# The last half in three column pieces, and the final norm's first half on GpSimd and ScalarE

## The diff under test

The second half's last three chunks run in three pieces of 256, 128 and 128 columns instead of two of 256; the sums of the third piece's squares take PSUM bank 4, so the groups turn over four banks instead of five. The first half's final scaling leaves VectorE: GpSimd multiplies by 1/rms and ScalarE by the norm's weight, in an order that `WEIGHED` sets. The stores follow the new pieces.

```diff
             self.eng.wait_ge(sem, value)
 
 
+PIECES = ((512, 256, 6), (768, 128, 7), (896, 128, 4))
+WEIGHED = {(1, 5): (0, 1), (1, 7): (2, 3), (2, 5): (4,), (2, 6): (5,)}
 def step(side):
     next(side, None)
 
...
                 q.wait_ge(s_out[s], 64)
                 reload_x(1536 + s * 512, s)
             for kp in range(4):
-                q.wait_ge(s_dve, DV.at("h", "GFB0", 2 * kp + 1))
+                q.wait_ge(s_act, AC.at("h", "GFB0", 2 * kp + 1))
                 e.dma_start(out=outv[:, 2 * kp:2 * kp + 2, 1024:1536],
                             in_=xs[:, 2 * kp:2 * kp + 2, 0:512]).then_inc(s_out[2], 16)
-            for qr in range(2):
-                t0 = 512 + qr * 256
+            for qr, (t0, n, _) in enumerate(PIECES):
                 for kp in range(4):
                     q.wait_ge(s_dve, DV.at("hq", qr, 2 * kp + 1))
-                    e.dma_start(out=outv[:, 2 * kp:2 * kp + 2, 1024 + t0:1024 + t0 + 256],
-                                in_=xs[:, 2 * kp:2 * kp + 2, t0:t0 + 256]).then_inc(s_out[2], 16)
+                    e.dma_start(out=outv[:, 2 * kp:2 * kp + 2, 1024 + t0:1024 + t0 + n],
+                                in_=xs[:, 2 * kp:2 * kp + 2, t0:t0 + n]).then_inc(s_out[2], 16)
             q.wait_ge(s_out[0], 64)
             q.wait_ge(s_out[1], 64)
-            q.wait_ge(s_out[2], 64 * 3)
+            q.wait_ge(s_out[2], 64 * 4)
 
         def gpsimd_engine(e):
             q = Lean(e)
...
             sums("G3B0")
             sums("G3B1")
             load(len(SLOT_LIST) - SLOT_NO["B", "WO1"] - 4)
+            for kc in range(8):
+                q.wait_ge(s_act, AC.at("r", "GFB0"))
+                e.tensor_tensor(out=xs_ap(kc, 0), in0=xs_ap(kc, 0), in1=r_ap(0),
+                                op=ALU.mult).then_inc(s_gps, GP.did("scaled", kc))
 
         def tensor_engine(t):
             q = Lean(t)
...
 
                 order = down_order(4)[:13]
 
+                BANK.n = 4
+                BANK.next %= 4
                 def quarter_sums(m):
                     q.wait_ge(s_act, AC.at("sq", "GFB1", m))
                     i = SQ.of("GFB1", m)
-                    for qr in range(2):
+                    for t0, n, bank in PIECES:
                         if m == 0:
-                            fixed(6 + qr, None)
-                        ins = ones(bank_ap(6 + qr, 256), sqt[:, i, qr * 256:(qr + 1) * 256], m == 0, False)
+                            fixed(bank, None)
+                        ins = ones(bank_ap(bank, n), sqt[:, i, t0 - 512:t0 - 512 + n], m == 0, False)
                     ins.then_inc(s_mm, MM.did("sum", "GFB1", m))
 
                 for g, (m, s) in enumerate(order):
...
                         if g >= 2 and order[g - 2][1] == 1:
                             quarter_sums(order[g - 2][0])
                     down_group(4, m, s, middle, nothing())
-                work = [(qr, m) for qr in range(2) for m in range(5, 8)]
+                work = [(qr, m) for qr in range(len(PIECES)) for m in range(5, 8)]
 
                 def quarter_sum(qr, m):
+                    _, n, bank = PIECES[qr]
                     q.wait_ge(s_act, AC.at("sqq", qr, m))
-                    ones(bank_ap(6 + qr, 256), sqt[:, SQ.of("q", qr, m), 0:256], False,
+                    ones(bank_ap(bank, n), sqt[:, SQ.of("q", qr, m), 0:n], False,
                          m == 7).then_inc(s_mm, MM.did("sumq", qr, m))
 
-                for n, (qr, m) in enumerate(work):
+                for i, (qr, m) in enumerate(work):
                     k = weights(4, f"DN2_{m}")
                     b, before = BANK.take(("dnq", qr, m), (DV, ("xq", qr, m)))
                     emptied(before)
+                    t0, n, _ = PIECES[qr]
                     for j in range(NJ):
-                        ins = t.matmul(bank_ap(b, 256), ring[:, k % RING_SLOTS, j * 128:(j + 1) * 128],
-                                       a_ap(j, 1)[:, qr * 256:(qr + 1) * 256], start=(j == 0), stop=(j == NJ - 1))
+                        ins = t.matmul(bank_ap(b, n), ring[:, k % RING_SLOTS, j * 128:(j + 1) * 128],
+                                       a_ap(j, 1)[:, t0 - 512:t0 - 512 + n], start=(j == 0), stop=(j == NJ - 1))
                     ins.then_inc(s_mm, MM.did("dnq", qr, m))
-                    if n == 0:
+                    if i == 0:
                         sum_rest("GFB0")
                     else:
-                        quarter_sum(*work[n - 1])
+                        quarter_sum(*work[i - 1])
                 quarter_sum(*work[-1])
 
             def halo_in():
...
                         square(xs_ap(m, 1), "GFB1", m, (MM, ("sum", "GFB1", m)))
 
                 def scale_quarter(qr):
-                    ra = rtmp[:, 512 + qr * 256:512 + (qr + 1) * 256]
+                    t0, n, bank = PIECES[qr]
+                    ra = rtmp[:, t0:t0 + n]
                     q.wait_ge(s_mm, MM.at("sumq", qr, 7))
-                    e.activation(out=ra, in_=bank_ap(6 + qr, 256), func=AF.Ln, scale=1.0 / D,
+                    e.activation(out=ra, in_=bank_ap(bank, n), func=AF.Ln, scale=1.0 / D,
                                  bias=epst[:, 0:1]).then_inc(s_act, AC.did("lnq", qr))
...
 
-                for n, (qr, m) in enumerate((qr, m) for qr in range(2) for m in range(5, 8)):
-                    i, before = SQ.take(("q", qr, m), (MM, ("sumq", qr, m)))
-                    emptied(before)
-                    q.wait_ge(s_dve, DV.at("xq", qr, m))
-                    t0 = 512 + qr * 256
-                    e.activation(out=sqt[:, i, 0:256], in_=xs[:, m, t0:t0 + 256],
-                                 func=AF.Square).then_inc(s_act, AC.did("sqq", qr, m))
-                    if n == 0:
-                        scale("GFB0")
-                    if n == 3:
-                        scale_quarter(0)
-                scale_quarter(1)
+                def weigh(kc):
+                    q.wait_ge(s_cst, 16)
+                    q.wait_ge(s_gps, GP.at("scaled", kc))
+                    e.activation(out=xs_ap(kc, 0), in_=xs_ap(kc, 0), func=AF.Copy,
+                                 scale=cvt[:, C_GF + kc:C_GF + kc + 1]).then_inc(s_act, AC.did("h", "GFB0", kc))
+                for qr, (t0, n, _) in enumerate(PIECES):
+                    for m in range(5, 8):
+                        i, before = SQ.take(("q", qr, m), (MM, ("sumq", qr, m)))
+                        emptied(before)
+                        q.wait_ge(s_dve, DV.at("xq", qr, m))
+                        e.activation(out=sqt[:, i, 0:n], in_=xs[:, m, t0:t0 + n],
+                                     func=AF.Square).then_inc(s_act, AC.did("sqq", qr, m))
+                        if m == 5:
+                            if qr == 0:
+                                scale("GFB0")
+                            else:
+                                scale_quarter(qr - 1)
+                        for kc in WEIGHED.get((qr, m), ()):
+                            weigh(kc)
+                scale_quarter(len(PIECES) - 1)
+                weigh(6)
+                weigh(7)
 
             def values_in(blk, work, full):
 
...
                     evict(p, m, s)
                     step(side)
 
-            def last_down(first_half):
+            def last_down():
                 order = down_order(4)[:13]
...
 
-                def evict_quarter(qr, m):
-                    t0 = 512 + qr * 256
+                def evict_piece(qr, m):
+                    t0, n, _ = PIECES[qr]
                     q.wait_ge(s_mm, MM.at("dnq", qr, m))
-                    e.scalar_tensor_tensor(out=xs[:, m, t0:t0 + 256], in0=bank_ap(BANK.of("dnq", qr, m), 256), scalar=0.5,
-                                           in1=xs[:, m, t0:t0 + 256], op0=ALU.mult,
+                    e.scalar_tensor_tensor(out=xs[:, m, t0:t0 + n], in0=bank_ap(BANK.of("dnq", qr, m), n), scalar=0.5,
+                                           in1=xs[:, m, t0:t0 + n], op0=ALU.mult,
                                            op1=ALU.add).then_inc(s_dve, DV.did("xq", qr, m))
 
-                def apply_quarter(qr, k0):
-                    t0 = 512 + qr * 256
+                def apply_piece(qr, chunks):
+                    t0, n, _ = PIECES[qr]
                     q.wait_ge(s_act, AC.at("rq", qr))
-                    for kc in (k0, k0 + 1):
-                        e.scalar_tensor_tensor(out=xs[:, kc, t0:t0 + 256], in0=xs[:, kc, t0:t0 + 256],
-                                               scalar=cvt[:, C_GF + kc:C_GF + kc + 1], in1=rtmp[:, t0:t0 + 256],
+                    for kc in chunks:
+                        e.scalar_tensor_tensor(out=xs[:, kc, t0:t0 + n], in0=xs[:, kc, t0:t0 + n],
+                                               scalar=cvt[:, C_GF + kc:C_GF + kc + 1], in1=rtmp[:, t0:t0 + n],
                                                op0=ALU.mult, op1=ALU.mult).then_inc(s_dve, DV.did("hq", qr, kc))
 
-                evict_quarter(0, 5)
-                step(first_half)
```

(29 more changed lines are left out.)

## The computation

```python
def rmsnorm(x, g):
    return x * lax.rsqrt(jnp.mean(x * x, axis=-1, keepdims=True) + EPS) * g

def swiglu(x, w_gate, w_up, w_down):
    return (jax.nn.silu(x @ w_gate) * (x @ w_up)) @ w_down      # 1024 -> 2816 -> 1024
...
    x = x + 0.5 * swiglu(rmsnorm(x, ffn1_norm), ...)
    x = x + merged @ w_out        # merged: gated pooling branch and gated attention branch
    x = x + 0.5 * swiglu(rmsnorm(x, ffn2_norm), ...)            # ends with the last down projection
    return rmsnorm(x, final_norm)                               # the last norm
```

## Baseline

| | us |
|---|---|
| timed runs before | 1496.25, 1793.31, 1800.26 (median 1793.31) |
| profiled execution, own time | 1496.65 |
| its span (slowest core, core 7) | 1495.1 |
| spans of the eight cores | 1491.8 to 1495.1 |
| busy: PE, DVE, ACT, POOL | 1470.1, 597.3, 452.5, 102.4 |
| share of PE in the chain that ended last | 95% |

### One profiled run, no edit

One profiled execution on the slowest core, in us unless ns is written; L12 is line 12 of the kernel. 1 busy time (PEld: TensorE's weight loads), 2 busy tenths in 40 slices (PEclk: granted clock), 3 DMA queues, 4 the chain that ended last, 5 costly groups with the idle time before them and its releaser, 6 DMA issues.

```text
span 1495.1 us, 20463 instructions; the slowest of 8 cores (1491.8 to 1495.1 us)
## 1 busy us (share of the span) xinstructions
PE 1470.1 (98%) x7672; PEld 680.1 (45%) x7672; DVE 597.3 (40%) x956; ACT 452.5 (30%) x683; POOL 102.4 (7%) x162
## 2 busy tenths in 40 slices
PE   7999999999999999999999999999999999999997
PEld 4444444444444444444444444444444444444445
DVE  2435546122537665322335321124627656221125
ACT  4223112211347634223122211112357534111112
POOL 1000000001000004000000000000000014000000
PEclk9999999999999999999999999999999999999999
DMA  8972346998640443633365893244530642533323
GB/s 168 185 155 47 59 85 104 191 172 141 107 92 2 77 94 92 114 77 67 57 126 90 184 222 58 50 78 79 85 67 2 111 87 48 94 67 63 63 50 113
DMA packets 33200, 142.88 MB, mean 96 GB/s; under 512 B 2896, under 2 KB 5328, under 8 KB 22736
## 3 DMA queue, kind: packets, MB, share of 16 engines
q0 software_dynamic: 18720, 115.09, 44.4%
q1 hardware_dynamic: 14384, 26.48, 5.6%
HBM read 248.25 MB, written 8.39 MB: 172 GB/s over the span
## 4 chain that ended last, share of the span: by engine, by line
PE 95%; DVE 2%; DMA 2%; issue 1%; ACT 1%; SPq 0%; DVEq 0%; POOL 0%; ACTq 0%; POOLq 0%
PE ps L657 45%; PE ps L673 21%; PE ps L539 11%; PE ps L775 7%; PE ps L838 4%; PE ps L821 2%; PE ps L797 2%; DMA xs<-xT 1%; PE ps L543 1%; PE ps L720 1%; DMA ring<-wst 1%; PE ps L621 0%; DVE hs L1233 0%; PE ps L736 0%; DVE areg L1233 0%
## 5 line engine op out<-in xcount | busy, mean ns | idle before, releaser
L657 PE MATMUL ps<-hs,ring 128*128 128x512 bf16 x3104 | 672.5, 379 | 0.3
L657 PEld LDWEIGHTS ps<-hs,ring 128*128 128x128 bf16 x3104 | 303.4, 98 | 367.1 <-issue 2.2
L673 PE MATMUL ps<-areg,ring 128*128 128x512 bf16 x1518 | 330.2, 379 | 0.0
L1340 DVE TENSOR_TENSOR areg<-ftmp,ps 128x512 bf16<-128x512 f32 x154 | 105.7, 688 | 404.3 <-PE ps L657 387.1
L673 PEld LDWEIGHTS ps<-areg,ring 128*128 128x128 bf16 x1518 | 148.6, 98 | 178.0
L1043 ACT ACTIVATE ftmp<-ps 128x512 f32<-128x512 f32 x154 | 92.0, 598 | 396.8 <-PE ps L657 396.8
L474 POOL DMA_DIRECT2D ring<-wst x122 | 64.7, 532 | 1277.8 <-PE ps L657 622.0
L969 ACT ACTIVATE sqt<-xs 128x512 bf16<-128x512 f32 x89 | 56.0, 631 | 261.6 <-DVE xs L1363 173.8
L539 PE MATMUL ps<-areg,ring 128*128 128x512 bf16 (+1 forms) x544 | 117.0, 367 | 0.0
L1363 DVE SCALAR_TENSOR_TENSOR xs<-ps,xs 128x512 f32<-128x512 f32 x53 | 36.6, 691 | 124.1 <-PE ps L673 124.1
L775 PE MATMUL ps<-hs,ring 128*128 128x512 bf16 x384 | 83.9, 379 | 0.0
(11 more groups left out here) (107 smaller groups left out, 889.8 us busy)
## 6 DMA issues: line engine op xcount, KB each, us to landing
ring<-wst POOLq DMA_DIRECT2D x80, 1024.0 KB, 10.6
ring<-wst POOLq DMA_DIRECT2D x40, 704.0 KB, 6.6
xs<-xT SPq DMA_DIRECT2D x3, 2048.0 KB, 24.2
outT<-xs SPq DMA_DIRECT2D x12, 512.0 KB, 24.5
areg<-xT SPq DMA_DIRECT2D x3, 1536.0 KB, 9.6
xs<-xT SPq DMA_DIRECT2D x8, 512.0 KB, 9.1
ring<-wst POOLq DMA_DIRECT2D x8, 256.0 KB, 7.9
outT<-xs SPq DMA_DIRECT2D x8, 256.0 KB, 2.4
```

The source lines that it names most:

```text
L657: ins = t.matmul(bank_ap(b), ring[:, k % RING_SLOTS, base + kc * 128:base + (kc + 1) * 128], hs[:, kc, cols], start=(kc == 0), stop=(kc == 7))
L673: ins = t.matmul(bank_ap(b), ring[:, sl, j * 128:(j + 1) * 128], a_ap(j, s), start=(j == 0), stop=(j == NJ - 1))
L1340: e.tensor_tensor(out=a_ap(j, s), in0=ftmp[:, TMP.of("silu", p, j, s), :], in1=bank_ap(BANK.of("up", p, j, s)), op=ALU.mult).then_inc(s_dv ...
```

## Expected

TensorE bounds until 1485.95 us; +5.7 us puts its end near 1491.5, the last weighting comes at about 1495, then 7.6 us of transfers and about 2 us landing: span about 1504.5, time 1505 us, range 1497 to 1513.

## On the chip

Run time went up by 0.72%.

The changed kernel takes 1508.67 us (median of seven runs) against 1497.93 us for the kernel before (also seven runs); the ratio is 1.0072 with a 95% interval of 1.0062 to 1.0082, so some 10.8 us slower. Two of the three executions listed ahead belong to a slower state, as does one of the changed kernel (1810.27 us), in which the cores of one die had a granted clock near 0.81; such executions are left out of every ratio here.

What follows compares the result with a forecast made beforehand.

Steps and rivals of the forecast that it cites:

- 1505 us, some 9 us slower: Whole kernel: 1505 us against 1496.25 us for the lowest run before, range 1497 to 1513 us.
- a change within 2%: Whole kernel: time within 2% of before, chance 0.96; faster by over 2% 0.01, slower by over 2% 0.03.
- A 128-column group needs 22 weight loads of 98 ns, 2.2 us: Last down projection, TensorE: three groups of 2.4 us become six of 2.2 us, about +5.7 us.
- TensorE ends near 1491.5 us: Last down projection: TensorE's end moves from 1485.95 us to near 1491.5 us through slower groups.
- GpSimd's 1.3 us: Final norm, first half: GpSimd takes 1.3 us for one 128x512 operation.
- The first half's last store stands ahead of the pieces' twelve: Last stores, SyncE in program order: all twelve piece stores, 2.5 MB, wait behind the first half's last one.
- as forecast (1495): Final norm: the first half's chunks 6 and 7 are weighted only after the last Exp, at about 1495 us.
- The term: Last stores: 2.5 MB at some 330 GB/s take 7.6 us, and the landing adds about 2 us.
- The chain behind TensorE's end: Final norm: eviction to Exp saves about 0.5 us; eight VectorE scalings fall from 0.41 to perhaps 0.27 us each, -1.1 us.
- The stated way out: End of kernel: 128-column matmuls at twice the pace and stores draining during VectorE's scaling give 1493 us; no separate chance.

## Looking back

### Why the prediction came near, by the wrong sum

The main cause: the first half's scaling was moved to GpSimd and ScalarE. With the three pieces alone, and that scaling left on VectorE, the kernel took 0.9999 of the time before (0.9988 to 1.0009); with the move it takes 1.0072. The move costs in two ways, which overlap. GpSimd's multiplications slow VectorE's scalings while they run, which holds up the evictions and with them TensorE; and the first half's last store, weighted last, holds twelve others back. Cutting GpSimd's multiplications to 64 columns (which leaves the first half's other columns without 1/rms) took 5.2 us off the changed kernel, issuing the stores in the order in which their data become ready 6.5 us, both together 8 us.

Two steps of the prediction failed. It gave a 128-column group the 2.2 us of its 22 weight loads, and the group took 1.24 us; and it put GpSimd's work at nothing for the other engines, and that work made VectorE's scalings take up to three times as long. The two errors cancelled in TensorE's end, which is luck.

- *1505 us, some 9 us slower.* The direction was right and 1508.67 us lies within the stated range of 1497 to 1513 us; the rise of 10.8 us was undersized by 2 us. Calling it a change within 2% was right as well, but the change is clear of noise.
- *A 128-column group needs 22 weight loads of 98 ns, 2.2 us, so TensorE ends 5.7 us later.* Wrong. The group advances in 1.24 us, 56 ns for a matmul, though each load is still recorded with 95 ns or more: the records of the loads overlap one another. Six such groups take about as long as three of 2.40 us. A load's recorded duration was read as its pitch; in the row that it was read from, 22 loads and 22 matmuls of 256 columns fill the same 2.4 us, so that row could not tell which of them set the pace.
- *TensorE ends near 1491.5 us.* It ended at 1491.75 us, by luck, for a reason the prediction did not have. GpSimd's 10.6 us of multiplications stretched VectorE's 256-column scalings from 0.48 us to 1.25 us on average, and to 1.49 us where the two ran side by side throughout; the evictions behind them came late, TensorE stood for 2.5 us at one time, and its granted clock then fell to 0.50, the 1.2 GHz level, where its last group took 2.27 us for 1.24. With GpSimd at 64 columns TensorE's last group ended 10.7 us behind the first half's 1/rms, against 15.1 us in the changed kernel and 10.2 us before (medians of the cores). The prediction had added GpSimd's 1.3 us to no other engine's time. That GpSimd's work alone does this was shown by a kernel in which VectorE did all the scaling and GpSimd eight multiplications that nobody needed: 1502.21 us against 1497.03 us without them. The trace of the kernel before could have priced this: some 250 us ahead of the end GpSimd adds squares while VectorE scales, and two scalings of 512 columns take 3.04 us there, against the 1.41 us of two in the last 25 us. GpSimd's adds, recorded with 1.15 us at the least, take up to 1.66 us there; the mean of 1.31 us, which the prediction used, mixes the two.

```profile
1245.33 2.72 POOL L483 TENSOR_TENSOR areg<-areg,sqt 128x512 f32<-128x512 f32 x2 [5.11 <-ACT sqt L969]
1245.56 3.04 DVE L1233 SCALAR_TENSOR_TENSOR hs<-xs,cvt,rtmp 128x512 bf16<-128x512 f32 x2
```

- *The first half's last store stands ahead of the pieces' twelve, with 2.5 MB behind it.* Right in mechanism: the last weighting ended at 1495.06 us, as forecast (1495), though that moment rests on TensorE's end and so on the same luck, and the twelve stores began 0.5 us later. The term was 9.6 us for transfer and landing and measured 10.9 us. The transfers (2.6 MB by the trace's bytes) ran from 1496.0 to 1505.3 us at a mean of 283 GB/s and not at 330: at 342 GB/s from 1497 to 1500 us, where nearly all rows had 1 KB, and at 285 from 1500.0 to 1502.8 us, where they had 512 bytes. SyncE's twelve issues took from 1495.6 to 1504.2 us, 0.4 to 1.2 us a store against 0.37 us in the kernel before; whether fewer and larger stores would have drained sooner was not tried.
- *The chain behind TensorE's end gets about 1.6 us shorter, and VectorE's last eight scalings fall to 0.27 us each.* Right: eight took 2.19 us, and VectorE ended 4.4 us behind TensorE's last group, against 5.9 us before. It did not reach the end of the span, which the stores set.
- *The stated way out, that 128-column matmuls run at twice the pace.* They do, and the time did not fall, because the evictions did not come at that pace and the stores did not drain meanwhile.

The Trainium skill, page "SBUF — State Buffer", section "Who interferes with whom", says that VectorE and GpSimd share a pair of ports, that a VectorE instruction with two SBUF inputs contends with a GpSimd instruction that reads SBUF, and that one with at most one such input does not, outside the 2-port modes. By that rule VectorE's scalings should suffer and its evictions from PSUM should not; the trace agrees, with 480 ns becoming 1246 ns for the one, and for the other 287 ns beside GpSimd and 288 ns without it.

What stays open: with GpSimd at 64 columns and the stores in the order of readiness the kernel was still 0.19% (0.08% to 0.3%) above the one before. Weighting the first half's last chunks earlier as well did not bring that back (1.0014, 1.0005 to 1.0023). The first store, issued 6.1 us behind the first half's 1/rms instead of 1.6 us, with transfers that run without a gap from then on, would explain it, and so in part would the smaller stores; neither was tried alone.

### What to carry to other kernels

Work given to GpSimd is not free for VectorE: ask whether VectorE runs operations with two SBUF inputs in that time, and what stands behind them in its program order, here the evictions that TensorE was waiting for. When a chunk becomes ready later or on another engine, look at every queue that issues in program order: an order in which twelve stores, eight of them ready for 2 us or more, stood behind one that became ready late cost 6.5 us. And take a matmul's pace from how a group advances, not from the duration of its weight loads.

### What was not expected of the hardware

- Matmuls of 128 columns with a new weight load each advanced every 56 ns (22 in 1.24 us), while each load is recorded with 95 ns or more (min/median/max of all loads of this line in the changed kernel, with 128 and with 256 columns):

```profile
L736 PEld LDWEIGHTS ps<-areg,ring x198: 95/98/152, 1469.6 to 1491.3; 128*128 128x128 bf16 x198
```

The Trainium skill, page "TensorE: Matmul & The Clock Gate", section "Back-to-back issue gap", gives about 81 ns for such a matmul in a stream with loads; the trace has less, and the trace decides.
- The contention costs VectorE far more than GpSimd. In the changed kernel GpSimd's first four multiplications, with no scaling of VectorE's beside them, took 1262 ns each (1476.0 to 1480.9 us); further on, with scalings beside them throughout (1482.9 to 1485.6 us), they took 1446 ns, and VectorE's 480 ns became 1487 ns, one operation for each of GpSimd's:

```profile
L525 POOL TENSOR_TENSOR xs<-xs,rtmp 128x512 f32<-128x512 f32 x4 | 5.0, 1262 | 39.1 <-ACT rtmp L1008 39.1
...
L525 POOL TENSOR_TENSOR xs<-xs,rtmp 128x512 f32<-128x512 f32 x3 | 4.3, 1446 | 0.0
L1426 DVE SCALAR_TENSOR_TENSOR xs<-xs,cvt,rtmp 128x256 f32<-128x256 f32 x3 | 4.3, 1487 | 0.0
```

- Stores of 512-byte rows need not lengthen the end: with the pieces alone, whose last eight stores have such rows, the span ended 2.7 us behind VectorE's last operation (median of the cores), against 3.2 us before. In a full queue they do move more slowly, at 285 GB/s against 342 with rows of 1 KB in the changed kernel.
